# A 25th expert weight buffer made of small tensors, with the gating's scratch in the output buffer

## What was changed

A 25th expert buffer, Y, is put between L and X in the order of the buffers. It consists of a new front of 1280 columns, which holds the router weights, the late constants and the parameters, and of the first 768 columns of the work memory, from which the expert scratch moves away. Psel, sg and hmid move into the output buffer ysb, and the gating's lg, rt, oh, pick and rtx into the same memory (hT); Pwt and PwT move up in kq. As Y is overwritten by expert weights, the second layer loads the parameters, late constants and router weights again, by the SP queue; the router weights came by ACT's queue before. The FFN gain is copied to a small tensor of its own. The buffer Y is given free by TensorE when the rank matmul is done; X afterwards, by ACT, as before.

```diff
-KEPT = ["ident", "before", "headsum"]
+KEPT = ["ident"]
+LATE = ["before", "headsum"]
...
-    return ["N0", "N1"] + ring[0:8] + ["C", "D", "S0", "S1", "K2", "S3", "S2", "K"] + ring[8:12] + ["L", "X"]
+    return ["N0", "N1"] + ring[0:8] + ["C", "D", "S0", "S1", "K2", "S3", "S2", "K"] + ring[8:12] + ["L", "Y", "X"]
...
-        work = sb("work", [P, NKQ + NEB + NSH])
+        space = sb("space", [P, FRONT + NKQ + NEB + NSH])
+        work = space[:, FRONT:FRONT + NKQ + NEB + NSH]
...
+        slot["Y"] = space[:, 0:SLOT]
...
-        pars = sb("pars", [P, LAYERS, NPAR])
-        rws = sb("rws", [P, KD, NLOG])
+        rws = space[:, 0:NRW].rearrange("p (k c) -> p k c", k=KD)
+        late = space[:, NRW:NRW + NLATE]
+        pars = space[:, NRW + NLATE:NRW + NLATE + LAYERS * NPAR].rearrange("p (l n) -> p l n", l=LAYERS)
+        gffn = sb("gffn", [P, LAYERS, KD])
...
-        lg = sb("lg", [P, TT, NLOG])
...
+        pick = hT[:, 1024:1280].rearrange("p (a j c) -> p a j c", a=4, j=TT)
+        lg = hT[:, 1536:1616].rearrange("p (j c) -> p j c", j=TT)
...
-        Psel = kq[:, 0:256].rearrange("p (t s) -> p t s", t=TT)
-        Pwt = kq[:, 256:512].rearrange("p (t s) -> p t s", t=TT)
-        PwT = kq[:, 512:768]
-        sg = kq[:, 768:1024]
-        hmid = kq[:, 1024:1280]
+        Psel = ysb[:, 0, 256:512].rearrange("p (t s) -> p t s", t=TT)
+        Pwt = kq[:, 768:1024].rearrange("p (t s) -> p t s", t=TT)
+        PwT = kq[:, 1024:1280]
+        sg = ysb[:, 1, 0:DE]
+        hmid = ysb[:, 1, DE:2 * DE]
...
             for l in range(LAYERS):
+                if l:
+                    sync.wait_ge(moe_freed, y_free[l - 1])
+                    sync.dma_start(pars, params).then_inc(par_in, 16)
                 for i in range(1 - l, NMIX):
...
                     if l and i == 5:
 
                         sync.wait_ge(moe_freed, scratch_free[l - 1])
+                        sync.dma_start(late, consts[:, NCONST:NCONST + NLATE]).then_inc(late_in, 16)
                         sync.dma_start(shapes[:, NKEPT:NCONST], consts[:, NKEPT:NCONST]).then_inc(const_in, 16)
+                        sync.dma_start(rws, router_w[:, l]).then_inc(rw_in, 16)
                         sync.dma_start(lvl_raw, level_masks).then_inc(lvl_in, 16)
...
                 done(mm, "rank")
+                b, u = bank_of["rank"]
+                pe.wait_ge(full[b], upto(l, full[b], u + 1))
+                pe.sem_inc(mix_freed, 1)
...
+                act.wait_ge(mix_freed, last_mix[l] - 1)
                 act.sem_inc(mix_freed, 1)
                 act.wait_ge(routed, upto(l, routed, 1))
-                if l + 1 < LAYERS:
-                    act.dma_start(rws[:, :, :], router_w[:, l + 1]).then_inc(rw_in, 16)
...
             dve.wait_ge(par_in, 16)
+            dve.tensor_copy(gffn[:, :, :], pars[:, :, PAR["gain_ffn"][0]:PAR["gain_ffn"][1]])
             for l in range(LAYERS):
+                dve.wait_ge(par_in, 16 * (l + 1))
```

More of the change, by code:

```diff
@@ L103 @@
 NPAR = _at
-NKEPT = len(KEPT) * P + 32 + COUNT + 8
+NKEPT = len(KEPT) * P + COUNT + 8
 NCONST = NKEPT + len(CONST) * P + T + 384 + 2 * T
+NLATE = len(LATE) * P + 32
+NRW = KD * NLOG
+FRONT = 1280
+assert NRW + NLATE + LAYERS * NPAR <= FRONT
 assert NCONST - NKEPT + T + P <= SLOT
@@ L135, in load_plan @@
             gone(b, "mix", turns)
+        mixed = count["mix"]
         for m in range(NMOE):
@@ L141, in load_plan @@
             loads.append((b, turns[b].pop(0), landed[b]))
-        plan.append((loads, wide[NMOE % len(wide)], last["D"][1]))
+        plan.append((loads, wide[NMOE % len(wide)], last["D"][1], last["Y"][1], mixed))
         ring = sorted(ring, key=lambda b: last[b][1])
-    return [loads for loads, _, _ in plan], plan[-1][1], last, [n for _, _, n in plan]
+    return [p[0] for p in plan], plan[-1][1], last, [p[2] for p in plan], [p[3] for p in plan], [p[4] for p in plan]
 def psum_plan():
@@ L174, in trunk @@
 def trunk(nc, x_in, consts, level_masks, params, w_mix, router_w, e_gate, e_up, e_down, gain_final, row_store, out):
-    loads, gain_slot, last_use, scratch_free = load_plan()
+    loads, gain_slot, last_use, scratch_free, y_free, last_mix = load_plan()
     bank_of, uses, per_layer = {}, [0] * 8, {}
@@ L247, in trunk @@
         colA = part["colA"].rearrange("p (j c) -> p j c", j=TT)
-        lg = sb("lg", [P, TT, NLOG])
         lgT = part["lgT"]
[L250 to L253, removed]
         sel = sb("sel", [P, 2, TT, EXPERTS + 4])
+        pick = hT[:, 1024:1280].rearrange("p (a j c) -> p a j c", a=4, j=TT)
+        lg = hT[:, 1536:1616].rearrange("p (j c) -> p j c", j=TT)
+        rtx = hT[:, 1616:1648].bitcast(U32).rearrange("p (a j c) -> p a j c", a=2, j=TT)
+        oh = hT[:, 1648:1696].rearrange("p (j a c) -> p j a c", j=TT, a=3)
+        rt = hT[:, 1792:1920].rearrange("p (j c) -> p j c", j=TT)
         nround_f = sb("nround_f", [P, 2 * QUADS])
@@ L260, in trunk @@
         kept = shapes[:, 0:o].rearrange("p (a b) -> p a b", b=P)
-        fold = shapes[:, o:o + 32]
-        iota = shapes[:, o + 32:NKEPT]
+        iota = shapes[:, o:NKEPT]
+        fold = late[:, len(LATE) * P:NLATE]
         o = NKEPT + len(CONST) * P
@@ L270, in c @@
         def c(name):
+            if name in LATE:
+                return late[:, LATE.index(name) * P:(LATE.index(name) + 1) * P]
             return kept[:, KEPT.index(name), :] if name in KEPT else cst[:, CONST.index(name), :]
@@ L401, in trunk @@
         const_in = sem("const_in")
+        late_in = sem("late_in")
         first_half = sem("first_half")
@@ L493, in _ @@
                     if l == 0 and i == 2:
-                        sync.dma_start(shapes[:, 0:NCONST], consts).then_inc(const_in, 16)
+                        sync.dma_start(late, consts[:, NCONST:NCONST + NLATE]).then_inc(late_in, 16)
+                        sync.dma_start(shapes[:, 0:NCONST], consts[:, 0:NCONST]).then_inc(const_in, 16)
                     if l and i == 5:
                         sync.wait_ge(moe_freed, scratch_free[l - 1])
+                        sync.dma_start(late, consts[:, NCONST:NCONST + NLATE]).then_inc(late_in, 16)
                         sync.dma_start(shapes[:, NKEPT:NCONST], consts[:, NKEPT:NCONST]).then_inc(const_in, 16)
+                        sync.dma_start(rws, router_w[:, l]).then_inc(rw_in, 16)
                         sync.dma_start(lvl_raw, level_masks).then_inc(lvl_in, 16)
@@ L661, in _ @@
                 gbank = begin("gates")
-                if l == 0:
-                    pe.wait_ge(const_in, 16)
+                pe.wait_ge(late_in, 16 * (l + 1))
                 pe.wait_ge(lgT_ready, upto(l, lgT_ready, 1))
@@ L1141, in gates @@
                 act.sem_inc(free[bank_of[("gate", s)][0]], 1)
-            act.dma_start(pars[:, :, :], params).then_inc(par_in, 16)
+            act.dma_start(pars, params).then_inc(par_in, 16)
             act.wait_ge(init_done, 2)
@@ L1151, in _ @@
                     act.dma_start(lvl_raw, level_masks).then_inc(lvl_in, 16)
-                    act.dma_start(rws[:, :, :], router_w[:, 0]).then_inc(rw_in, 16)
+                    act.dma_start(rws, router_w[:, 0]).then_inc(rw_in, 16)
                 else:
@@ L1160, in _ @@
                 act.activation(rstd_row[:, :], rstd_row[:, :], ACT.Exp, scale=-0.5).then_inc(rstd_ready, 1)
-                act.wait_ge(par_in, 16)
+                act.wait_ge(par_in, 16 * (l + 1))
                 act.activation(ea[:, :], pv(l, "a_log", 0, GH), ACT.Exp).then_inc(gates_e, 1)
@@ L1779, in _ @@
                                               in1=pick[:, 0, :, :], op0=ALU.add, op1=ALU.mult))
-                gq = pv(l, "gain_ffn", 0, KD)
+                gq = gffn[:, l, :]
                 def select(q4, ids, n):
@@ L1897 @@
     tiles = {n: a.astype(np.float32) for n, a in tiles.items()}
-    consts = np.concatenate([tiles[n] for n in KEPT] + [row % 32 == i[None, 0:32], np.broadcast_to(count, (P, COUNT + 8))]
-                            + [tiles[n] for n in CONST] + [maskc, dist, np.cos(ang), np.where(i[:, None] % HD < HD // 2, -1.0, 1.0) * np.sin(ang)], 1).astype(np.float32)
+    consts = np.concatenate([tiles[n] for n in KEPT] + [np.broadcast_to(count, (P, COUNT + 8))]
+                            + [tiles[n] for n in CONST] + [maskc, dist, np.cos(ang), np.where(i[:, None] % HD < HD // 2, -1.0, 1.0) * np.sin(ang)]
+                            + [tiles[n] for n in LATE] + [row % 32 == i[None, 0:32]], 1).astype(np.float32)
     half_ = i % HD
```

## The program it belongs to

```python
def hybrid_layer(x, ...):
    h = rms_norm(x, norm_mix)
    proj = jnp.einsum('btd,dp->btp', h, w_in)
    ...                                   # gated DeltaNet, retention and mLSTM heads
    x = x + jnp.einsum('btm,md->btd', mix, w_out)
    x = x + hierarchical_moe(rms_norm(x, norm_ffn), ...)
    return x

def hierarchical_moe(h, ...):
    group_p, group_idx = lax.top_k(softmax(tok @ router_group), 1)
    ...                                   # top 2 of the 8 experts in that group
    for e in range(N_EXPERTS):
        y = (jax.nn.silu(tok @ expert_gate[e]) * (tok @ expert_up[e])) @ expert_down[e]
        out = out + combine[:, e:e + 1] * y
    return out
```

## The kernel as it stood

| | |
|---|---|
| time, median of 3 runs | 828.52 us (826.68 to 829.78) |
| profiled execution: time, span | 827.74 us, 825.9 us |
| TensorE (PE) busy; VectorE (DVE); ScalarE (ACT) | 786.7; 313.3; 204.8 us |
| DMA, 226 to 262 us and 262 to 390 us (first layer's experts) | 419 and 421 GB/s |
| DMA, 640 to 712 us (second layer's experts) | 421 GB/s |
| DMA, 434 to 610 us (second layer's mixer) | 185 GB/s, PE busy 173.99 of 176 us |
| first layer: rank matmul's last piece, first expert matmul, end of the expert rounds | 220.31, 225.28, 415.27 us |
| second layer: rank matmul's last piece, first expert matmul | 624.64, 629.61 us |
| one expert round on PE without a wait | 225.28 to 244.96 us |

### Its profile

How to read it: one execution, slowest core, us unless ns; L and a number is a source line. 1 busy time by engine, 2 the same in 40 slices (tenths; PEclk the granted TensorE clock), 3 DMA queues, 4 the chain that set the end, 5 groups by cost and what they waited for, 6 DMA issues and landing times.

```text
span 825.9 us, 16735 instructions
## 1 busy us (share of the span) xinstructions
PE 786.7 (95%) x6604; PEld 560.3 (68%) x6604; DVE 313.3 (38%) x746; ACT 204.8 (25%) x434; POOL 3.1 (0%) x13
## 2 busy tenths in 40 slices
PE   8999999999999998799999999999999999999966
PEld 7876889888855554355588768888787545454423
DVE  4757343662611111111177563436635111111102
ACT  2353551531400100000114445326212010100003
POOL 0000000000000000000000000000000000000000
PEclk9999999999899999799999999999999999999988
DMA  9952254494799999999996322745949999999995
GB/s 351 406 181 77 103 202 151 149 389 163 282 422 419 420 420 421 420 421 421 418 417 253 125 106 64 266 139 174 367 190 367 423 420 419 422 419 421 421 421 223
DMA packets 41209, 253.86 MB, mean 307 GB/s; under 512 B 4784, under 2 KB 9392, under 8 KB 12208
## 3 DMA queue, kind: packets, MB, share of 16 engines
q1 hardware_dynamic: 40416, 251.88, 76.6%
q10 hardware_dynamic: 720, 0.98, 0.3%
HBM read 250.35 MB, written 1.44 MB: 305 GB/s over the span
## 4 chain that ended last, share of the span: by engine, by line
PE 71%; DMA 11%; DVE 10%; issue 3%; ACT 3%; DVEq 0%; SPq 0%; ACTq 0%; POOLq 0%
PE ps L1055 13%; PE ps L605 12%; DMA ring<-e_up 11%; PE ps L1024 8%; PE ps L1076 7%; PE ps L936 6%; PE ps L783 4%; PE ps L1084 4%; PE ps L1088 3%; PE ps L828 2%; PE ps L634 2%; DVE work L1560 2%; DVE xn L1441 1%; PE ps L861 1%; PE ps L795 1%
## 5 line engine op out<-in xcount | busy, mean ns | idle before, releaser
L605 PE MATMUL ps<-hT,ring 128*128 128x256 f32 x800 | 183.4, 382 | 0.0
L605 PEld LDWEIGHTS ps<-hT,ring 128*128 128x128 f32 x800 | 148.3, 190 | 22.8 <-issue 3.8
L1024 PEld LDWEIGHTS ps<-work,xn 128*128 128x128 f32 x640 | 74.6, 195 | 10.3 <-issue 8.2
L1024 PE MATMUL ps<-work,xn 128*128 128x128 f32 x640 | 78.4, 282 | 1.9 <-DVE work L1786 1.9
L1055 PE MATMUL ps<-ring,hT 128*32 128x256 f32 x1088 | 67.9, 395 | 4.5 <-DMA ring<-e_up 4.5
L1055 PE MATMUL ps<-work,hT 128*32 128x256 f32 x960 | 60.1, 394 | 10.3 <-DMA work<-e_gate 5.7
L936 PE MATMUL ps<-xn,ring 128*128 128x256 f32 x256 | 57.8, 381 | 0.0
L1055 PEld LDWEIGHTS ps<-ring,hT 128*32 128x32 f32 x1088 | 34.6, 113 | 31.8 <-DMA ring<-e_up 8.4
L1055 PEld LDWEIGHTS ps<-work,hT 128*32 128x32 f32 x960 | 28.9, 112 | 38.5 <-issue 11.9
L1786 DVE TENSOR_TENSOR work<-shapes,sel 128x128 f32<-128x128 f32 x40 | 10.0, 289 | 114.0 <-PE ps L1062 113.7
L936 PEld LDWEIGHTS ps<-xn,ring 128*128 128x128 f32 x256 | 48.1, 190 | 7.2 <-issue 0.7
(11 more groups left out here) (291 smaller groups left out, 874.3 us busy)
## 6 DMA issues: line engine op xcount, KB each, us to landing
ring<-e_up SPq DMA_DIRECT2D x48, 1024.0 KB, 26.3
ring<-w_mix SPq DMA_DIRECT2D x33, 1024.0 KB, 9.8
ring<-e_down SPq DMA_DIRECT2D x32, 1024.0 KB, 26.0
work<-e_gate SPq DMA_DIRECT2D x32, 1024.0 KB, 20.3
more_buf<-e_gate SPq DMA_DIRECT2D x16, 1024.0 KB, 18.7
ring<-e_gate SPq DMA_DIRECT2D x16, 1024.0 KB, 19.1
work<-e_up SPq DMA_DIRECT2D x16, 1024.0 KB, 24.3
shapes<-e_down SPq DMA_DIRECT2D x8, 1024.0 KB, 22.2
```

The lines of the kernel that those rows point to most:

```text
L605: mm = pe.matmul(bank, slot_w(i)[:, k, ct * P:(ct + 1) * P], hT3[:, k, :], start=(k == 0), stop=(k == KD - 1))
L1024: mm = pe.matmul(ps[:, 4 + 3 * half_, kk * P:(kk + 1) * P], xn3[:, j, k * P:(k + 1) * P], Psel[:, j, :], start=(j == 0), stop=(j == TT - 1))
```

## On the chip

Change in run time: -0.68%.

The changed kernel took 821.47 us (median of 5 runs, 819.76 to 823.14) beside 826.89 us for the kernel before (5 runs, 825.61 to 829.78). The ratio is 0.9932, 95% interval 0.9917 to 0.9948: 5.6 us less, between 4.3 and 6.9.

The account below looks back on a forecast made before the run. The prediction took the weight stream (DMA at 421 GB/s) to bound both expert stages; one tile earlier per layer, 2 x 2.48 = 4.96 us less, side costs small or off the path, gave 823.8 us, between 821.8 and 826.5.

Parts of the forecast that it names:

- main cause of the gain: Before each expert stage: the new buffer's tile is sent in DMA idle time, so every later tile comes 2.48 us earlier.
- predicted sum of 4.96 us: Both layers' expert stages: one place in the weight stream gained in each, 2 x 2.48 us less.
- 2.48 us per tile: Expert stages: stream time of one 1 MB tile, from two landings twelve tiles and 29.81 us apart.
- the room in the second layer: Before the second expert stage: two tiles, 4.97 us, fit into the 5.41 us between issues at 625.31 and 630.72 us.
- The reloads: Second layer: parameters, late constants and router weights loaded again, 0.46 MB or 1.1 us, behind the last expert tile, off the path.
- strongest way to a slower kernel: Second layer's front: waiting reloads hold up the queue by 7 us or more, giving 831 us; slower by over 0.5%: 0.05.

Follow-up runs that it names:

- second comparison: The changed kernel run once more, with a bounded register load on GpSimd, against the kernel before: 821.71 us, ratio 0.9948 (0.9930 to 0.9966).

## Looking back

### Why the prediction was wrong

**The main cause of the gain was named rightly.** The prediction said that the weight stream sets the pace of both expert stages and that the new buffer moves one tile per layer into time in which the DMA stands idle. With all of the change but the buffer, the kernel took 826.98 us beside 826.30 us for the kernel before (ratio 1.0013, 0.9996 to 1.0031): nothing is left of the gain. With all 25 buffers, but the new one's tile held back until the first recycled buffer was free, it took 827.23 us (ratio 1.0011, 0.9995 to 1.0028): nothing is left either. So the gain of 5.6 us (ratio 0.9932, 0.9917 to 0.9948; 4.3 us in a second comparison, ratio 0.9948) is the tile sent early, not the number of buffers and not the moved scratch. It isn't the clock either: the mean granted clock of the timed runs has the same median, 0.982, in the kernel before (27 runs) and in the changed one (5 runs). One run doesn't fit: the kernel before with one expert tile per layer not sent, which should have gained as much, took 824.92 us, 1.0 us less (3.1 less to 1.0 more), and why is open.

The Trainium skill says in "Perfetto Trace Analysis", section "Optimization Strategy", that consistent bubbles on the engine that should be saturated can mean that there isn't enough SBUF for the next tile. The trace agrees, though the gap comes once a layer here: in the first layer of the kernel before the DMA moved 33 and 8 GB/s in two stretches of 2 us for want of a free buffer, and in the second layer, at a mean clock of 0.91, it was busy for 0.86 of 40 us without the buffer and for 0.93 with it.

**The step that failed is the starting point and the width of the range.** The prediction took 4.7 us off 828.52 us, the median of three runs, and gave 823.8 us with a lower end of 821.8. Those three runs were high. With two more runs the median was 826.89 us; 27 others gave 826.30 us and lay between 822.33 and 828.93. The predicted sum of 4.96 us taken from 826.30 is 821.3 us, and 821.47 was measured; that it comes so close is partly luck, as the sum puts every layer at a full tile and the second comparison gave 4.3 us. The three runs themselves spread over 3.1 us, and the lower end lay only 2.0 us below the estimate.

**What moves single runs.** The prediction took the two layers as alike except for their length. In the profiles they aren't, because TensorE's granted clock fell to 0.50 (1.2 GHz) for some microseconds in some routings: in the first layer in one profile, in the second in another, in both in a third. PE had been busy nearly throughout before it fell. In the kernel before the low clock put off the first expert matmul by 2.75 us (19.21 us after the mixer in the first layer, 16.46 in the second), and with it the release of the first recycled buffer. In the second layer the clock fell in the kernel with all of the change but the buffer, and not in the kernel before: the DMA moved 345 and 376 GB/s in 40 us, and from the mixer's end to the last matmul it took 208.83 and 207.05 us. At the start the same 24 pieces of matmul work took 5.42 us in three traces and 7.08 to 7.21 us in three others. The time of a run goes with the clock: of the 27 runs of the kernel before, the three with a mean granted clock of 0.987 or 0.988 took 822.33 to 823.04 us, the four with 0.979 took 825.27 to 828.93. That the routings and the start make up the spread is argued, not shown: where the clock fell in each timed run isn't recorded. The Trainium skill, "TensorE: Matmul & The Clock Gate", section "Part 1: The HAM clock gate (the "warmup" mystery)", says that one kernel had 6, 11 or 14 slow matmuls at its start in different runs; a start that varies agrees with it, though the granted clock is given as 1.00 there and no run here separates chance from a pattern.

**2.48 us per tile.** The prediction put both layers at this full price of a place in the stream. It holds where the idle time is long enough. In the second layer at the low clock the buffer was worth 2.76 us (206.07 instead of 208.83 us from the mixer's end to the last matmul). At equal clocks the changed kernel was ahead by 1.1 tiles after 40 us (mean clock 0.91), by 1.0 (0.96), and by 0.7 to 0.9 (1.00: 394 and 400 against 376 GB/s). (Two of these three set one layer beside the other.) Where the clock stays high, the first recycled buffer comes earlier, and there is less than one tile of idle time to fill. The prediction read the room in the second layer from the issue times, 5.41 us between the residual's tile and the first recycled one. But the DMA was still at work on earlier tiles when the residual's went out at 625.31 us (from and to, length, busy us of PE, PEld, DVE, ACT and POOL, granted clock, DMA share, GB/s):

```profile
617.00:627.00 10.00, 8.84 (x77) 8.57 (x77) 7.83 (x36) 3.54 (x8) 0.00 (x0) 1.00 1.01 424
627.00:633.00 6.00, 6.00 (x88) 4.40 (x86) 3.81 (x15) 1.28 (x1) 0.00 (x0) 1.00 0.73 233
```

It was busy up to 627 us and for 0.73 of the next 6 us, which leaves about 1.6 us idle.

**The reloads.** The prediction priced parameters, late constants and router weights at 1.1 us of stream off the path, and its strongest way to a slower kernel was that they hold up the second layer's front by 7 us. They did not: by PE's timeline, from the end of the first layer's expert rounds to the end of the second mixer it took 197.20 us in the kernel after and 197.21 us in the one with the reloads but without the buffer, against 198.04 before. So this stretch even became 0.8 us shorter; of that nothing shows in the time of the kernel without the buffer. The Trainium skill, "DMA: Bandwidth & Descriptors", section "Issuing engines are not separate DMA queues", says that transfers issued by different engines run on the same DMA engines and interleave; that no cost of moving the router weights from ScalarE's queue to SP's shows here fits it (ratio 1.0013, 0.9996 to 1.0031, with that move and without the buffer), but no run makes this move alone.

### What to carry to other kernels

Where a stream of weights sets the pace, a further buffer is worth the transfer that it lets start in a hole of the DMA, no more: look for the hole first, in what the DMA moves and not in the times of issue, and see that the buffer is free before it. The same 25th buffer released some microseconds later was worth nothing. Take the base of an absolute forecast from enough runs, and give the range at least the spread that those runs show.

### What the runs showed of the hardware

- TensorE's granted clock can fall to half for a few microseconds in one layer and not in the other, in the same program: 0.50 from about 212 to 218 us in the first layer of the kernel before, 1.00 throughout the second layer's routing. A stage paced by DMA pays for it too, since the buffers come free later: 345 against 376 GB/s over 40 us of the second layer without the new buffer, and 208.83 against 207.05 us for the stage.
- Times of one kernel go with its mean granted clock: 822.33 to 823.04 us at 0.987 and 0.988 (3 of 27 runs), 825.27 to 828.93 us at 0.979 (4 of 27).
- The first projection's 24 pieces took 5.42 us in three traces and 7.08, 7.12 and 7.21 us in three others, while the profile gave a granted clock of 1.00 for those microseconds in all six.
